# Three of eight chunks of four norms scaled on GpSimd instead of VectorE

## The chip, the cores and the metric

One Trainium2 chip, one of its cores. The time is that of one execution on the device, in microseconds, as the median of several runs. TensorE's clock has two levels, 1.2 and 2.4 GHz; the profile gives the granted one as a share of the higher. The engines are called PE (TensorE), DVE (VectorE), ACT (ScalarE), POOL (GpSimd, also called Pool) and SP (SyncE, which issues DMAs).

## The reference

One step of a two-layer decoder trunk for 1024 prompt positions and 8 single tokens (1032 columns together), model width 1024. In front of each part stands a norm: an RMSNorm in front of the cross-attention, the MLP and the second layer's mixer, and inside that mixer a LayerNorm followed by swish.

```python
def rmsnorm(x, g):
    y = x * lax.rsqrt(jnp.mean(x * x, axis=-1, keepdims=True) + EPS)
    return y * g
...
    y = jax.nn.silu(layernorm(y + b_dw, ln_g, ln_b))
    return y @ w_pw2, new_buf
...
def trunk(x, ...):
    for l in range(2):
        h = rmsnorm(x, norm_mix[l])
        x = x + mixer(h)                 # l = 0: DeltaNet and FoX heads; l = 1: Conformer module
        x = x + cross_attn(rmsnorm(x, norm_x[l]), ...)
        x = x + mlp(rmsnorm(x, norm_f[l]), l)
    return rmsnorm(x, norm_out)
```

## The kernel before, in words

Activations lie with features on the 128 partitions: a tensor of width 1024 is 8 chunks of 128x1032. Products with precision above one pass are made in three: weight and activation are each split into an upper part, rounded to the short type of TensorE, and a lower part, the rest. `product3_tile` (line 557 is its matmul) makes one output chunk from 8 input chunks, with 3 passes of 3 column groups for each, 9 matmuls in all; for the first output chunk it waits chunk by chunk for the norm's lower parts (semaphore `nm_out`).

Pool splits the weights of the product tiles in advance, two buffers deep: `split_tile` multiplies `w_raw` by ones into `w_hi` (line 304) and subtracts into `w_lo` (line 305). A split begins when TensorE has finished the tile that used the buffer before. SP loads `w_raw` when a split is done.

A norm has a number n. ScalarE squares the chunks, VectorE adds them up (line 450, where the chunk was first made by the residual addition in line 446), TensorE sums over partitions, ScalarE takes the root, VectorE the reciprocal, TensorE broadcasts it over the partitions, and ScalarE copies it out of PSUM into `rbc` (lines 397 and 399, which raises `nm_cp`). Then, for the norms whose result goes into a three-pass product (n = 2, 3, 4, 5, 7, 8):

- VectorE (`dve_scale`, line 506) makes chunk c times weight times `rbc` into one of two buffers `tt`;
- ScalarE (`act_hi`, line 411) copies it, rounded, into `h_hi`; in norm 5 it first makes swish in place (line 410);
- VectorE (`rest`, line 500) subtracts `h_hi` from it into `h_lo`, which raises `nm_out`. Before the scale of chunk c it waits for the lower part of chunk c - 2, whose buffer it takes.

Norms 3 and 8 stand in front of the two MLPs, norm 4 in front of the first product of the Conformer module (`pw1`), norm 5 is the LayerNorm with swish in front of `pw2`, and norms 2 and 7 in front of the cross-attention, where TensorE works on the memory's keys and values meanwhile. Each engine runs its own list in order; what follows on Pool behind these norms is the split of the next product's tiles (3, 8), the set-up of the convolution `pool_conformer` (4), or the load of the memory `pool_memory` (5).

Of the kernel before, what the change touches and what calls it, by code (L numbers as in the profile page):

```python
# [12 lines left out]
P = 128  # L13
D = 1024
KC = D // P
SEQ, NB = 1024, 8
T = SEQ + NB
# [9 lines left out]
FF_GROUPS = 4  # L27
ARENA = 5 * KC * T + 2688 + 6144
ARENA_BYTE = 16512

F32 = mybir.dt.float32
# [3 lines left out]
ALU = mybir.AluOpType  # L35
# [66 lines left out]
def build(nc, xT_in, memT_in, vecs_in, x_spill, wall, wallb, wgate_in, st_gconv_in, st_cconv_in, pages_in, kpool, vpool, fpool, st_gdn,  # L102
          cmk, cmv, yT, fkT, fv, flf, gdn_p, gconv, gkeep, gdn_s, cconv, ckeep, mkT, mv):
    ctx = ExitStack()
    with ctx:
# [3 lines left out]
        def sem(name):  # L109
            return ctx.enter_context(nc.semaphore(name))  # L110
# [46 lines left out]
        def v(name, c=0, n=1):  # L157
            return vec[:, VOFF[name][0] + c:VOFF[name][0] + c + n]
# [148 lines left out]
        def pool_split(pool, t0, t1):  # L307

            with S["pool"].loop((t1 - t0) // 2, 2) as i:
                for s in range(2):  # L310
                    split_tile(pool, s, i, t0)

        def split_tiles(pool, *names):
            pool_split(pool, TILE0[names[0]], TILE0[names[-1]] + dict(STREAM_B)[names[-1]])
# [19 lines left out]

        OUT0 = {n: 8 * n for n in range(10)}
        SPLIT = {2: 0, 3: 1, 4: 2, 5: 3, 7: 4, 8: 5}
        SPREAD_AT = {0: 2048, 1: 3584, 6: 3584, 2: 2048, 7: 2048}

        def bufs(n):
# [62 lines left out]
        def act_scale(act, n):  # L402

            for c in range(KC):
                act_hi(act, n, c)

        def act_hi(act, n, c):
            act.wait_ge(nm_t, 8 * SPLIT[n] + c + 1)
            if n == 5:
                S["act"].link(nc.scalar.activation(tt[:, c % 2], tt[:, c % 2], ACT.Silu, bias=v("ln_b", c)))  # L410
            nc.scalar.activation(h_hi[:, c, :], tt[:, c % 2], ACT.Copy).then_inc(nm_hi, 1)

        def act_mixed_norms(act, l, name):

# [73 lines left out]
        def dve_scale(dve, n, src, dst, width, gain):  # L488

            rbc = bufs(n)[2]  # L490
            dve.wait_ge(nm_cp, n + 1)
            if n not in SPLIT:
                for c in range(KC):
                    nc.vector.scalar_tensor_tensor(out=dst[:, c, :], in0=src[:, c, :], scalar=v(gain, c), in1=rbc[:, 0:width],
                                                   op0=ALU.mult, op1=ALU.mult).then_inc(nm_out, 1)
                return

            def rest(c):
                dve.wait_ge(nm_hi, 8 * SPLIT[n] + c + 1)
                nc.vector.tensor_tensor(h_lo[:, c, :], tt[:, c % 2], h_hi[:, c, :].bitcast(F32), ALU.subtract)\  # L500
                    .then_inc(nm_out, 1)

            for c in range(KC):
                if c >= 2:
                    dve.wait_ge(nm_out, OUT0[n] + c - 1)
                nc.vector.scalar_tensor_tensor(out=tt[:, c % 2], in0=src[:, c, :], scalar=v(gain, c), in1=rbc[:, 0:width],  # L506
                                               op0=ALU.mult, op1=ALU.mult).then_inc(nm_t, 1)
                if c:
                    rest(c - 1)
            rest(KC - 1)  # L510


        def pe_product(pe, name, pairs, src, width, wait_src):
# [94 lines left out]
        def store(pool, dst, src):  # L608
            n_stored[0] += 1
            pool.dma_start(dst, src).then_inc(stored, 16)  # L610
# [1206 lines left out]
        def pool_cross(pool, l):  # L1817

            if l == 0:
                pool_memory(pool)  # L1820
                pool_split(pool, 2, TILE0["out"] + 8)
            pool_hand_back(pool, f"mk{l}")
            if l == 0:
                pool_keep_states(pool)
            pool_hand_back(pool, f"mv{l}")
            if l == 0:
                pool.wait_ge(stored, kept["states"])
                pool.sem_inc(states_kept, 1)
            xq = TILE0[f"xq{l}"]
            pool_split(pool, xq, xq + 2)  # L1830
            pool.wait_ge(*freed(f"mv{l}", 2))
            store(pool, mkT[l].rearrange("(c p) m -> p c m", p=P), m_k)
            store(pool, mv[l].rearrange("(t p) n -> p t n", p=P), m_v)
            pool.wait_ge(nm_out, OUT0[X_NORM[l]] + 8)
            store(pool, x_spill, xT[:])
            pool_split(pool, xq + 2, xq + 8)
            xo = TILE0[f"xo{l}"]
            pool_split(pool, xo, xo + 2)
            pool.wait_ge(stored, 16 * n_stored[0])

            def key_row(b, e):
                pool.dma_start(k_ring[:, e], cmk[l, b].rearrange("a (p t) n -> p (a t) n", t=2))\
                    .then_inc(xa[f"ring{e}"], 16)

            def value_row(b):
                pool.dma_start(v_slot(b), cmv[l, b].rearrange("(p t) (a n) -> p (t a) n", t=2, a=2))\
                    .then_inc(xa[V_DONE[b][0]], 16)

            def next_key(n):
                pool.wait_ge(xa["free"], 8 * l + n - 1)  # L1850
                key_row(slice(n, n + 1), n % 2)

            for n in range(2):
                key_row(slice(n, n + 1), n)
            value_row(0)
            next_key(2)
            next_key(3)
            pool.wait_ge(xa["s"], 8 * l + 4)
            value_row(1)
            value_row(2)  # L1860
            for n in range(4, 7):
                next_key(n)
            pool.wait_ge(xa["s"], 8 * l + 8)
            value_row(3)
            v_wait(pool, l, 0)
            value_row(4)
            next_key(7)
            pool.wait_ge(xa["t"], 8 * l + 8)
            v_wait(pool, l, 1)
            value_row(7)  # L1870
            pool.wait_ge(xa["free"], 8 * l + 7)
            value_row(5)
            pool.wait_ge(xa["o"], 8 * l + 8)
            v_wait(pool, l, 2)
            value_row(6)
            pool.wait_ge(xa["pv"], 9 * l + 6)
            pool.dma_start(xT[:], x_spill).then_inc(fs["back"], 16)
            pool_split(pool, xo + 2, xo + 8)
            split_tiles(pool, f"up{l}0", f"down{l}{FF_GROUPS - 1}")

        def pe_cross(pe, l):
            mm = nc.tensor.matmul
# [258 lines left out]
        def pool_conformer(pool):  # L2141
            pool.wait_ge(nm_out, 40)
            nc.gpsimd.memset(glu[:, :, 0:CC - 1], 0.0).then_inc(cm["pad"], 1)
            pool.dma_start(d_st, st_cconv_in).then_inc(cm["st"], 16)
            w0 = VOFF["w_dw"][0] + 4 * CC
            for a in range(4):
                pool.dma_start(d_taps[32 * a:32 * a + 32].rearrange("p g c t -> p g (c t)"),
                               vecs_in[:, w0:w0 + 4 * CC].rearrange("(g p) n -> p g n", g=4)).then_inc(cm["taps"], 16)
# [205 lines left out]
        @block.gpsimd  # L2354
        def _(pool):
            S["pool"] = Steps(pool, pool_steps)
            pool_consts(pool)
            pool_fox(pool)
            store(pool, fkT.rearrange("(c p) t -> p c t", p=P), kf)
            store(pool, fv[0:SEQ, :].rearrange("(t p) n -> p t n", p=P), vf)  # L2360
            store(pool, fv[SEQ:T, :], vs[P - NB:P])
            store(pool, flf[0:SEQ, :].rearrange("(t p) n -> p t n", p=P), lf[:, 0:QT, :])
            store(pool, flf[SEQ:T, :], lf[P - NB:P, QT, :])
            pool_fox_rows(pool)
            pool_conv(pool)
            pool_key_pages(pool)
            pool.wait_ge(conv_silu, 15)

            store(pool, gkeep, st_gconv_in.rearrange("p c j b -> p c (j b)")[:, :, NB:])
            store(pool, ckeep.rearrange("p c (b j) -> p c b j", b=NB), st_cconv_in[:, :, :, 1:])  # L2370
            store(pool, gconv, c_tail)
            pool_gdn(pool)
            pool_gdn_rows(pool)
            pool.wait_ge(stored, 16 * n_stored[0])
            pool_split(pool, 0, 2)
            pool.wait_ge(cat_lo, 8)
            pool_row_states(pool)
            pool_cross(pool, 0)
            pool_split(pool, TILE0["pw1"], TILE0["pw1"] + 2)
            pool_conformer(pool)  # L2380
            pool_gates(pool)
            pool.wait_ge(cm["out"], 8)
            store(pool, cconv, d_tail)
            pool.wait_ge(nm_out, 48)
            pool_memory(pool)
            pool_split(pool, TILE0["pw2"] + 2, TILE0["pw2"] + 8)
            pool.wait_ge(stored, 16 * n_stored[0])
            pool_cross(pool, 1)
            for c in range(0, KC, 2):
                pool.wait_ge(nm_out, OUT0[9] + c + 2)  # L2390
                store(pool, yT.rearrange("p (c t) -> p c t", c=KC)[:, c:c + 2], y_out[:, c:c + 2])
            pool.wait_ge(stored, 16 * n_stored[0])
# [239 lines left out]
```

## Time and profile before

| | us |
|---|---|
| median of 3 runs | 3913.39 |
| the 3 runs | 3917.06, 3898.0, 3913.39 |
| the profiled execution, its own time | 3915.41 |
| its span, first to last instruction | 3913.7 |
| TensorE's matmuls busy in the span | 3616.3 |
| VectorE busy | 1575.9 |
| ScalarE busy | 706.2 |
| Pool busy | 1251.8 |

The mean granted clock of TensorE was 0.954. A row of a timeline gives the start in us from the span's beginning, the duration, engine, line, operation, what is written and read, and how many such instructions in a row are merged; in square brackets stands the time for which the engine had waited before it, and for whom. Matmuls are pipelined, so a row's duration overlaps the next one's; the distance of two starts is the better measure.

### The profile page before, as it was taken

The numbers are of one execution on the slowest core, as the hardware profiler recorded it, in microseconds if no ns is written. First come the engines' busy times: TensorE is split into PE (matmuls) and PEld (weight loads), VectorE is DVE, ScalarE is ACT, GpSimd is POOL, SyncE is SP. The second block draws the span as 40 slices with busy tenths as digits, with TensorE's granted clock in tenths as the row PEclk, the third lists the DMA queues.
The fourth block names the chain that finished last, engine by engine and source line by source line (L and its number), as shares of the span: only waits on it lengthen the run. The fifth ranks groups of instructions, "written<-read, shape, count | busy, mean of one in ns | idle before, by whom it ended". The sixth has DMA issues, their size and how long they took to land.

```text
span 3913.7 us, 54918 instructions
## 1 busy us (share of the span) xinstructions
PE 3616.3 (92%) x22419; PEld 3324.6 (85%) x22419; DVE 1575.9 (40%) x1570; ACT 706.2 (18%) x1032; POOL 1251.8 (32%) x654
## 2 busy tenths in 40 slices
PE   9988899899998979999999989948997989999997
PEld 7766667688898969999999989728896989999997
DVE  3045498534252152513131336984206241313142
ACT  2034322122211221201010111113113120101010
POOL 2001011223132304444444536503130434444442
PEclk9999999899799989999999999969998999999998
DMA  2000255544325241111111111511424211111111
GB/s 90 33 11 12 75 179 172 104 124 120 121 65 189 81 172 43 36 45 49 43 49 49 44 50 43 122 31 44 129 108 149 73 35 46 49 44 48 48 44 59
DMA packets 87237, 296.18 MB, mean 76 GB/s; under 512 B 10937, under 2 KB 12106, under 8 KB 80434
## 3 DMA queue, kind: packets, MB, share of 16 engines
q1 hardware_dynamic: 69906, 198.02, 17.4%
q0 software_dynamic: 17184, 95.99, 7.0%
q8 instruction: 117, 1.92, 0.2%
q14 instruction: 30, 0.25, 0.0%
HBM read 268.08 MB, written 26.94 MB: 75 GB/s over the span
## 4 chain that ended last, share of the span: by engine, by line
PE 78%; DVE 9%; issue 8%; ACT 3%; DMA 2%; POOL 1%; DVEq 0%; POOLq 0%; SPq 0%; ACTq 0%
PE ps L557 51%; PE ps L527 6%; PE ps L542 2%; PE ps L628 2%; PE ps L1429 1%; PE ps L788 1%; PE ps L1804 1%; PE ps L1422 1%; PE ps L1431 1%; PE ps L1809 1%; PE ps L807 1%; DMA w_raw<-wallb 1%; PE ps L1387 1%; DVE la L2276 1%; DVE la L506 1%
## 5 line engine op out<-in xcount | busy, mean ns | idle before, releaser
L304 POOL TENSOR_TENSOR w_hi<-w_raw,ones 128x1024 fp32r<-128x1024 f32 x192 | 466.2, 2428 | 1262.6 <-PE ps L557 1147.9
L557 PE MATMUL ps<-h_hi,w_hi 128*128 128x344 f32 x3072 | 659.6, 323 | 48.9 <-DVE h_lo L500 35.2
L557 PE MATMUL ps<-h_lo,w_hi 128*128 128x344 f32 x3072 | 655.0, 322 | 0.0
L557 PE MATMUL ps<-h_hi,w_lo 128*128 128x344 f32 x3072 | 651.2, 320 | 0.0
L557 PEld LDWEIGHTS ps<-h_hi,w_hi 128*128 128x128 f32 x3072 | 519.3, 189 | 55.4 <-issue 35.5
L305 POOL TENSOR_TENSOR w_lo<-w_raw,w_hi 128x1024 fp32r<-128x1024 f32 x192 | 553.0, 2880 | 15.1
L557 PEld LDWEIGHTS ps<-h_lo,w_hi 128*128 128x128 f32 x3072 | 523.1, 190 | 0.0
L557 PEld LDWEIGHTS ps<-h_hi,w_lo 128*128 128x128 f32 x3072 | 514.4, 189 | 0.0
L557 PE MATMUL ps<-a_lo,w_hi 128*128 128x344 f32 x1536 | 325.9, 320 | 0.0
L557 PE MATMUL ps<-a_hi,w_hi 128*128 128x344 f32 x1536 | 325.8, 320 | 0.0
L557 PE MATMUL ps<-a_hi,w_lo 128*128 128x344 f32 x1536 | 324.3, 319 | 0.0
L2104 DVE TENSOR_TENSOR la<-la 128x1032 f32<-128x1032 f32 x64 | 157.7, 2464 | 383.1 <-ACT la L2093 383.1
L557 PEld LDWEIGHTS ps<-a_lo,w_hi 128*128 128x128 f32 x1536 | 260.0, 189 | 0.0
L557 PEld LDWEIGHTS ps<-a_hi,w_hi 128*128 128x128 f32 x1536 | 258.6, 188 | 0.0
L557 PEld LDWEIGHTS ps<-a_hi,w_lo 128*128 128x128 f32 x1536 | 255.9, 188 | 0.0
L1730 DVE TENSOR_TENSOR xT<-xT,ps 128x1032 f32 x48 | 59.0, 1229 | 453.4 <-PE ps L557 453.4
L2093 ACT ACTIVATE la<-ps 128x1032 f32<-128x1032 f32 x64 | 66.3, 1036 | 963.3 <-PE ps L557 963.3
L527 PE MATMUL ps<-hT,w 128*128 128x344 f32 x768 | 227.3, 459 | 1.2 <-ACT wk L1044 1.2
L527 PEld LDWEIGHTS ps<-hT,w 128*128 128x128 f32 x768 | 148.3, 193 | 78.9 <-issue 4.8
L2276 DVE SCALAR_TENSOR_TENSOR la<-la,vec 128x1024 f32<-128x1024 f32 (+1 forms) x120 | 206.8, 1810 | 0.0
L2107 DVE TENSOR_TENSOR a_lo<-la,a_hi 128x1032 f32 x64 | 127.5, 1993 | 87.3 <-ACT a_hi L2095 87.3
L446 DVE TENSOR_TENSOR xT<-xT,ps 128x1032 f32 x32 | 39.3, 1230 | 211.7 <-PE ps L557 211.7
(445 smaller groups left out, 4181.2 us busy)
## 6 DMA issues: line engine op xcount, KB each, us to landing
w_raw<-wallb SPq DMA_DIRECT2D x224, 512.0 KB, 3.6
xT<-vpool SPq DMA_DIRECT2D x128, 256.0 KB, 2.9
xT<-kpool SPq DMA_DIRECT2D x64, 256.0 KB, 3.1
xT<-kpool POOLq DMA_DIRECT2D x64, 256.0 KB, 3.7
xT<-cmk POOLq DMA_DIRECT2D x16, 1024.0 KB, 5.2
la<-cmv POOLq DMA_DIRECT2D x14, 1024.0 KB, 7.4
w<-wall SPq DMA_DIRECT2D x13, 1024.0 KB, 5.4
x<-x_spill SPq DMA_DIRECT2D x32, 270.0 KB, 11.2
```

The lines of the kernel that those rows point to most:

```text
L304: S["pool"].link(nc.gpsimd.tensor_tensor(w_hi[:, s], w_raw[:, s], one, ALU.mult))
L305: nc.gpsimd.tensor_tensor(w_lo[:, s], w_raw[:, s], w_hi[:, s].bitcast(F32), ALU.subtract).then_inc(w_split, 1)
L446: nc.vector.tensor_tensor(at_chunk(xT, i * 4 + j), at_chunk(xT, i * 4 + j), psum_set(j % 2), ALU.add)\
L527: ins = nc.tensor.matmul(ps[:, 3 * st + n, 0:cn], w[:, s, k, o * P:(o + 1) * P], src[:, k, c0:c0 + cn], start=(k == 0), stop=(k == KC - 1))
L542: ins = nc.tensor.matmul(ps[:, 3 * st + n, 0:N3], w[:, s, k, o * P:(o + 1) * P], src[:, k, n * N3:(n + 1) * N3], start=(k == 0), stop=(k = ...
L557: ins = nc.tensor.matmul(ps[:, 3 * (j % 2) + n, 0:N3], wt[:, j % 2, k, :], src[:, k, n * N3:(n + 1) * N3], start=(k == chunks[0] and n_pas ...
L628: return nc.tensor.matmul(ps[:, V_BANK[g], 0:n], xT[:, k, at_:at_ + P], w_v1[:, k, :] if s else w[:, 0, k, :], start=(k == 0), stop=(k == ...
L1730: epilogue(dve, name, pairs, lambda i, j, st: nc.vector.tensor_tensor(at_chunk(xT, i * 4 + j), at_chunk(xT, i * 4 + j), psum_set(st), ALU. ...
L2093: nc.scalar.activation(thirds(tt[:, j % 2]), psum_set(j % 2), ACT.Relu).then_inc(psum_free, 1)
L2104: nc.vector.tensor_tensor(tt[:, j % 2], tt[:, j % 2], tt[:, j % 2], ALU.mult).then_inc(ff_sq, 1)
L2107: nc.vector.tensor_tensor(a_lo[chunk].rearrange("p a n -> p (a n)"), tt[:, j % 2], a_hi[chunk].rearrange("p a n -> p (a n)").bitcast(F32), ...
L2276: ins = vv.scalar_tensor_tensor(out=d_y[:, h] if t < CC - 1 else x[:, 0:SEQ], in0=x[:, t:t + SEQ], scalar=w_tap(c, t), in1=d_y[:, h], op0= ...
```

## The change

In the norms 3, 4, 5 and 8 the chunks 2, 4 and 6 are no longer scaled by VectorE. Pool multiplies them by `rbc` alone, into `hp`, which is the room of `h_lo` under another name and type, at the chunk's own place. ScalarE then applies the weight vector with its rounding copy (in norm 5 with its swish), and VectorE multiplies by the weight and subtracts in one instruction, in place (in norm 5 it only subtracts). Chunks 0, 1, 3, 5 and 7 go as before; VectorE scales them through the two `tt` buffers, and the lower parts are made in the order of the chunks. Norms 2 and 7 stay as they were.

```diff
+        POOLED = {n: (2, 4, 6) if n in (3, 4, 5, 8) else () for n in range(10)}
+        OWN = {n: [c for c in range(KC) if c not in POOLED[n]] for n in range(10)}
...
+        hp = at("hp", ARENA - 6144 - XW, [P, KC, T])
...
+        def scaled(n, c):
+
+            return hp[:, c, :] if c in POOLED[n] else tt[:, OWN[n].index(c) % 2]
+
         def act_hi(act, n, c):
-            act.wait_ge(nm_t, 8 * SPLIT[n] + c + 1)
+            x, pooled = scaled(n, c), c in POOLED[n]
+            if pooled:
+                act.wait_ge(nm_p, P0[n] + POOLED[n].index(c) + 1)
+            else:
+                act.wait_ge(nm_t, T0[n] + OWN[n].index(c) + 1)
+            gain = v(GAIN[n], c) if pooled else 1.0
             if n == 5:
-                S["act"].link(nc.scalar.activation(tt[:, c % 2], tt[:, c % 2], ACT.Silu, bias=v("ln_b", c)))
-            nc.scalar.activation(h_hi[:, c, :], tt[:, c % 2], ACT.Copy).then_inc(nm_hi, 1)
+                S["act"].link(nc.scalar.activation(x, x, ACT.Silu, bias=v("ln_b", c), scale=gain))
+                gain = 1.0
+            nc.scalar.activation(h_hi[:, c, :], x, ACT.Copy, scale=gain).then_inc(nm_hi, 1)
+
+        def pool_scale(pool, n, src):
+
+            pool.wait_ge(nm_cp, n + 1)
+            for c in POOLED[n]:
+                nc.gpsimd.tensor_tensor(scaled(n, c), src[:, c, :], bufs(n)[2], ALU.mult).then_inc(nm_p, 1)
...
             def rest(c):
                 dve.wait_ge(nm_hi, 8 * SPLIT[n] + c + 1)
-                nc.vector.tensor_tensor(h_lo[:, c, :], tt[:, c % 2], h_hi[:, c, :].bitcast(F32), ALU.subtract)\
-                    .then_inc(nm_out, 1)
-
-            for c in range(KC):
-                if c >= 2:
-                    dve.wait_ge(nm_out, OUT0[n] + c - 1)
-                nc.vector.scalar_tensor_tensor(out=tt[:, c % 2], in0=src[:, c, :], scalar=v(gain, c), in1=rbc[:, 0:width],
+                hi = h_hi[:, c, :].bitcast(F32)
+                if c in POOLED[n] and n != 5:
+                    ins = nc.vector.scalar_tensor_tensor(out=h_lo[:, c, :], in0=scaled(n, c), scalar=v(gain, c), in1=hi,
+                                                         op0=ALU.mult, op1=ALU.subtract)
+                else:
+                    ins = nc.vector.tensor_tensor(h_lo[:, c, :], scaled(n, c), hi, ALU.subtract)
+                ins.then_inc(nm_out, 1)
+
+            done = 0
+            for r, c in enumerate(OWN[n]):
+                if r >= 2:
+                    dve.wait_ge(nm_out, OUT0[n] + OWN[n][r - 2] + 1)
+                nc.vector.scalar_tensor_tensor(out=scaled(n, c), in0=src[:, c, :], scalar=v(gain, c), in1=rbc[:, 0:width],
                                                op0=ALU.mult, op1=ALU.mult).then_inc(nm_t, 1)
-                if c:
-                    rest(c - 1)
-            rest(KC - 1)
+                if r:
+                    for k in range(done, OWN[n][r - 1] + 1):
+                        rest(k)
+                    done = OWN[n][r - 1] + 1
+            for k in range(done, KC):
+                rest(k)
...
-            split_tiles(pool, f"up{l}0", f"down{l}{FF_GROUPS - 1}")
+            up = TILE0[f"up{l}0"]
+            pool_split(pool, up, up + 2)
+            pool_scale(pool, F_NORM[l], xT)
+            pool_split(pool, up + 2, TILE0[f"down{l}{FF_GROUPS - 1}"] + 8)
...
             pool_split(pool, TILE0["pw1"], TILE0["pw1"] + 2)
+            pool_scale(pool, 4, xT)
             pool_conformer(pool)
             pool_gates(pool)
             pool.wait_ge(cm["out"], 8)
             store(pool, cconv, d_tail)
+            pool_scale(pool, 5, glu_y)
             pool.wait_ge(nm_out, 48)
             pool_memory(pool)
```

## Rows read from the trace of the kernel before

**Rows 1.** The page's shares of the chain that ended last, by engine.

```profile
PE 78%; DVE 9%; issue 8%; ACT 3%; DMA 2%; POOL 1%; DVEq 0%; POOLq 0%; SPq 0%; ACTq 0%
```

**Rows 2.** Line 500 in the whole span: who waited for it (us, times).

```profile
  PE ps L557: 35.2, 24
```

**Rows 3.** Waits of PE in norms 3 and 5: us in total, times, longest us.

```profile
PE ps L557 <- DVE h_lo L500: 8.3, 6, 5.0
...
PE ps L557 <- DVE h_lo L500: 10.0, 6, 6.2
```

**Rows 4.** Timeline of norm 3, its beginning.

```profile
1564.85 0.17 ACT L399 ACTIVATE la<-ps 128x8 f32<-128x8 f32 x1
...
1565.06 2.50 DVE L506 SCALAR_TENSOR_TENSOR la<-xT,vec,la 128x1032 f32<-128x1032 f32 x2 [5.23 <-ACT la L399]
...
1567.48 1.23 DVE L500 TENSOR_TENSOR h_lo<-la,h_hi 128x1032 fp32r<-128x1032 f32 x1
...
1568.75 1.29 DVE L506 SCALAR_TENSOR_TENSOR la<-xT,vec,la 128x1032 f32<-128x1032 f32 x1
...
1568.86 1.20 PE L557 MATMUL ps<-h_hi,w_hi 128*128 128x344 f32 x3 [4.97 <-DVE h_lo L500]
...
1571.58 0.98 PE L557 MATMUL ps<-h_hi,w_hi 128*128 128x344 f32 x3
```

**Rows 5.** Busy us by engine (instructions), granted clock, DMA, in two stretches of norm 3.

```profile
1568.80:1571.50 2.70, 2.64 (x9) 2.67 (x10) 2.67 (x3) 1.06 (x1) 0.00 (x0) 0.50 0.00 0
...
1576.00:1586.00 10.00, 7.44 (x42) 6.59 (x43) 8.66 (x8) 3.28 (x4) 0.00 (x0) 1.00 0.00 0
```

**Rows 6.** Timeline of norm 3, its end.

```profile
1582.32 2.45 DVE L500 TENSOR_TENSOR h_lo<-la,h_hi 128x1032 fp32r<-128x1032 f32 x2
...
1583.60 0.74 PE L557 MATMUL ps<-h_hi,w_hi 128*128 128x344 f32 x3 [0.79 <-DVE h_lo L500]
...
1585.12 0.63 PE L557 MATMUL ps<-h_hi,w_hi 128*128 128x344 f32 x3
...
1586.78 2.38 POOL L304 TENSOR_TENSOR w_hi<-w_raw,ones 128x1024 fp32r<-128x1024 f32 x1 [32.65 <-PE ps L557]
```

**Rows 7.** Timeline of norm 5, beginning and end on VectorE and ScalarE.

```profile
2648.45 2.50 DVE L506 SCALAR_TENSOR_TENSOR la<-la,vec 128x1032 f32<-128x1032 f32 x2 [5.23 <-ACT la L399]
...
2649.78 1.16 ACT L410 ACTIVATE la<-la,vec 128x1032 f32<-128x1032 f32 x1
...
2651.94 1.14 ACT L410 ACTIVATE la<-la,vec 128x1032 f32<-128x1032 f32 x1
...
2669.31 1.23 DVE L500 TENSOR_TENSOR h_lo<-la,h_hi 128x1032 fp32r<-128x1032 f32 x1 [1.18 <-ACT h_hi L411]
```

**Rows 8.** Timeline of Pool in the convolution, without VectorE beside it.

```profile
2355.39 2.02 POOL L2159 TENSOR_TENSOR la<-la 128x1032 f32 x1
...
2377.03 2.41 POOL L2159 TENSOR_TENSOR la<-la 128x1032 f32 x1
```

**Rows 9.** Timeline of VectorE in the convolution, read in four short stretches.

```profile
2394.07 1.27 DVE L2276 SCALAR_TENSOR_TENSOR la<-la,vec 128x1024 f32<-128x1024 f32 x1
...
2395.27 6.75 DVE L2276 SCALAR_TENSOR_TENSOR la<-la,vec 128x1024 f32<-128x1024 f32 x2
...
2401.95 3.04 DVE L2276 SCALAR_TENSOR_TENSOR la<-la,vec 128x1024 f32<-128x1024 f32 x1
...
2404.90 1.27 DVE L2276 SCALAR_TENSOR_TENSOR la<-la,vec 128x1024 f32<-128x1024 f32 x1
```

**Rows 10.** Timeline of the end of the product in front of norm 3.

```profile
1549.36 2.35 POOL L304 TENSOR_TENSOR w_hi<-w_raw,ones 128x1024 fp32r<-128x1024 f32 x1 [5.42 <-PE ps L557]
...
1549.44 1.23 DVE L446 TENSOR_TENSOR xT<-xT,ps 128x1032 f32 x1 [7.76 <-PE ps L557]
...
1551.79 2.34 POOL L305 TENSOR_TENSOR w_lo<-w_raw,w_hi 128x1024 fp32r<-128x1024 f32 x1
...
1551.80 3.42 DVE L450 TENSOR_TENSOR la<-la 128x1032 f32<-128x1032 f32 x1 [1.13 <-ACT la L385]
```

More of the change, by code:

```diff
@@ L336, in build @@
         SPLIT = {2: 0, 3: 1, 4: 2, 5: 3, 7: 4, 8: 5}
+        POOLED = {n: (2, 4, 6) if n in (3, 4, 5, 8) else () for n in range(10)}
+        OWN = {n: [c for c in range(KC) if c not in POOLED[n]] for n in range(10)}
+        T0, P0 = {}, {}
+        for n_ in (2, 3, 4, 5, 7, 8):
+            T0[n_] = sum(len(OWN[m_]) for m_ in T0)
+            P0[n_] = sum(len(POOLED[m_]) for m_ in P0)
+        GAIN = {2: "norm_x0", 3: "norm_f0", 4: "norm_mix1", 5: "ln_g", 7: "norm_x1", 8: "norm_f1"}
+        nm_p = sem("nm_p")
+        hp = at("hp", ARENA - 6144 - XW, [P, KC, T])
         SPREAD_AT = {0: 2048, 1: 3584, 6: 3584, 2: 2048, 7: 2048}
```

## The prediction

> **What bounds the kernel now.** The page comes first. TensorE carries the chain that ended last, with 78% of it [rows 1]. So a change in the norms is worth only what it takes from or adds to TensorE's waits. The view of line 500, the subtraction that makes a norm's lower parts, shows who waits for those: TensorE's matmuls, 35.2 us in 24 waits [rows 2]. TensorE's waits inside the four norms make up that sum: 8.3 us in the norm before the first MLP, 10.0 in the one with swish, and the other two share the 16.9 that are left [rows 3]. That leaves nothing for norms 2 and 7, which the change leaves alone.
>
> The timeline of the first of the four shows what a norm looks like. The last ScalarE copy of the broadcast root ends at 1565.02; VectorE makes two scaled chunks, then the first lower part from 1567.48, and TensorE starts at 1568.86. Its first chunk lasts until 1571.58, 2.72 us [rows 4]. In that stretch the granted clock is 0.50, the lower of TensorE's two levels (1.2 GHz); some us later it is 1.00 (2.4 GHz) [rows 5]. From then on VectorE paces it: a scale of 1.29 us and a subtraction of 1.23 us per chunk, 16 instructions from 1565.06 to 1584.77 (the last two start at 1582.32 and take 2.45), so 19.7 us [rows 4, 6], 2.5 us a chunk, while TensorE needs 1.52 us for one at full clock (1583.60 to 1585.12) and waits 0.79 us in front of most [rows 6]. Its last chunk begins 0.35 us behind the last lower part. Pool does nothing meanwhile: its next split waits 32.65 us for TensorE and begins at 1586.78 [rows 6]. That is the room which the change uses.
>
> **How much there is to win.** At most the waits between the chunks: 8.3 less the first wait of 5.0 leaves 3.3 us, in the swish norm 10.0 less 6.2 leaves 3.8 [rows 3]. Taken another way, with weight loads that start late included: from the second chunk's start at 1571.58 to the last one's at 1585.12 are 13.5 us for six chunks [rows 4, 6], and six chunks at 1.52 us are 9.1, so 4.4 us a norm and 18 us for four is the ceiling. That is under 0.5% of the run (19.6 us), which is about what a measurement of this kernel can tell from no change. The first wait stays: chunks 0 and 1 are still VectorE's.
>
> **What the change removes.** Three scales per norm on VectorE: 3 x 1.29 = 3.9 us [rows 4]. Three of its subtractions now carry a multiplication: a scale takes 0.06 us more than a subtraction [rows 4], so 0.2 us come back (not in the swish norm). Net 3.7 us of VectorE's 19.7. ScalarE's rounding of a pooled chunk gets a factor from the weight vector; ScalarE's swish with a vector operand takes 1.16 us [rows 7], and I cost the factor at nothing: even at that length ScalarE has over 1 us free in a chunk's 2.5, which is its cover; without it, the three passes could cost at most 3 x 1.16 us a norm, and in the swish norm, where the cover is small, the factor goes into a pass that has a vector operand already.
>
> **What it adds: three multiplications on Pool, 128x1032, two inputs in SBUF.** Running alone such an instruction took 2.02 us once and 2.41 us once [rows 8]. They start when the broadcast root is there, that is at the same moment as VectorE's scales, and whether both run at once decides the case. The convolution shows it. VectorE's chain of line 2276, also with two SBUF inputs, has instructions of 1.27 us, 1.20 apart (2394.07, then 2395.27). While Pool works on its own two-input instructions, two of them take from 2395.27 to 2401.95, 3.34 us each, and the next one 2.95 us (to 2404.90) [rows 9]. 3.34 less 1.20 is 2.14, just Pool's instruction. So the two engines take turns, and each turn of Pool costs VectorE 2.14 us. The end of the product in front of the first norm shows the same for a plain two-input addition: VectorE's sum of squares begins with Pool's instruction of 2.34 us at 1551.8 and takes 3.42 us, while the residual addition 2.4 us earlier, with one input in PSUM, keeps its 1.23 us beside Pool [rows 10]. All VectorE instructions of the changed loop have two inputs in SBUF (chunk and root; scaled chunk and upper part). They are of the kind that waits.
>
> The Trainium skill says this outright ("SBUF — State Buffer", section "SBUF: two separate sides"): the port pair that VectorE shares with GpSimd is an exclusive lock, held by whichever starts first for its whole instruction, also against a VectorE instruction with two SBUF inputs. By that rule each turn would cost Pool's full unhindered duration of 2.02 to 2.41 us in place of 2.14, and the four norms would come out 9 to 14 us slower; the trace agrees with the lock.
>
> **The sum for one norm.** Pool's three turns cost 3 x 2.14 = 6.4 us, VectorE saves 3.7: its last lower part is 2.7 us later, about 22.4 us after the first scale where it was 19.7. The order of turns does not matter, since Pool's three fall early and the sum of what both do is the same. It matters for the first chunk, which comes 4.3 to 6.4 us later, but TensorE then gets chunks at the old pace and its end is set by the end of the row. There the last four lower parts now follow each other about 1.25 us apart and TensorE at up to 1.52 us becomes the limit: it begins its last chunk up to 3 x 0.27 + 0.06 = 0.87 us behind the last part, where it was 0.35. I take 0.3 us for it. Together +3.0 us in each of three norms.
>
> In the swish norm ScalarE has two passes per chunk, 2.16 us apart (2649.78 to 2651.94) [rows 7], and cannot begin chunk 3 until VectorE's third scale is through. In front of that end lie three scales and a subtraction (about 5.0 us) and Pool's three turns (6.4): 11.4 us. Then five ScalarE pairs, 10.8, and the last subtraction, 1.2, with a handover of 0.1: 23.5 us. Before it was from 2648.45 to 2670.54, 22.1 us [rows 7]. So +1.4 us; the saved scales are not felt there, because ScalarE sets the pace.
>
> Sum: 3 x 3.0 + 1.4 = 10.4 us. Bounds from the rows: a turn of 2.95 - 1.20 = 1.75 us [rows 9] gives 3 x 1.9 + 0.2 = 6 us; one of 2.41 [rows 8] gives 3 x 3.8 + 2.2 = 14 us. I take 2.14, seen twice running and in the sum of squares too, 3.42 - 1.23 = 2.19 [rows 10].
>
> **Waits that are new.** ScalarE waits for Pool's count in front of chunks 2, 4 and 6; behind it stand the later roundings, for which VectorE's subtractions wait. With Pool's turns over by about 10 us after the root and chunk 4 wanted later, they cost nothing more; if Pool started late, chunk 2 would hold everything. In Pool's queue the split of tile 2 of the next product, the convolution's set-up and the load of the memory now stand behind the multiplications. The split is released only when TensorE has finished a whole tile, at 1586.78 before [rows 6], 21.7 us after the first scale and so over 11 us behind Pool's last turn; the other two wait, as before, for the norm's eighth lower part, so they move with it. SP's queue is untouched. After each norm TensorE bounds again, so what is lost there is not made up.
>
> The profiled execution took 3915.41 us for a span of 3913.7; the median shown is 3913.39. On the former the sum gives 3925.8, on the median 3923.8. I say 3924.
>
> **Rivals.** (1) Pool and VectorE do not hinder each other here, and the change does what its words say. For it: the residual addition beside Pool [rows 10]; against it: that one reads PSUM, and the chain of line 2276 does not escape [rows 9]. VectorE would then end 3.7 us earlier, TensorE 3.3; the swish norm would be held by ScalarE's 8 pairs (1.3 + 17.3 + 1.2 = 19.8, 2.3 us less). 3 x 3.3 + 2.3 = 12 us less: 3901. Chance 0.08.
>
> (2) Slower beyond measure: TensorE stays at its lower clock through the first tile of each norm. It begins each norm there (0.50 [rows 5]), about 10.1 us after the first scale (6.4 of Pool and 3.7 of VectorE). Eight chunks at 2.72 us end at 31.9 us, against 24.5 in my sum: +7.4 in three norms, +6.9 in the fourth, some 29 us more: 3953. Against it: chunks come every 2.5 us or faster once Pool is through, and at that pace the clock rose in the trace of before. It decides from about 2.3 us a norm, that is two of the last four chunks at the low clock. With gaps from a Pool turn between the first and second chunk it is likelier. Chance, with part of that price, 0.12.
>
> (3) Pool's turns are costlier than seen, because the three follow each other without a wait and VectorE loses its place between them as well: from a turn of 2.9 us on, 3 x 5.3 + 4 = 20 us. Nothing in [rows 9] shows it, Pool's longest instruction alone is 2.41. Chance 0.04.
>
> **How the numbers follow.** My own case has 0.76 and 3919 to 3928, with the spread of runs (3898 to 3917) some 8 us more on either side. Rival 1 takes in 3901, rival 2 up to 3953. The range from 3905 to 3940 leaves out most of rival 1 and the upper half of rival 2, and some scatter. Faster by over 0.5% needs more than the ceiling of 18 us: 0.03. Slower: most of rivals 2 and 3, and a little of my own case by scatter: 0.17. Within 0.5%: 0.80.
>
> **What the profile would show.** Right: line 506's and 500's instructions stretched to about 3.4 us while Pool's three multiplications run, and 1.2 to 1.3 us after them; the first matmul behind a norm 4 to 6 us later; the last chunk some 3 us later; line 557's waits for the lower parts up to about 50 us or more. Wrong: VectorE keeping 1.29 us beside Pool (rival 1), or the granted clock at 0.50 for chunks 3 to 7 (rival 2).

## The result, and the profile after

The changed kernel takes 3922.97 us (median of 13 runs, 3919.79 to 3929.3), the kernel before 3913.39 (13 runs beside it). The ratio is 1.0028, with a 95% interval from 1.0019 to 1.0037: slower by some 11 us (7 to 14 by the interval), within the bound that the prediction called no change, and on the side that it named (3924, a ratio of 1.0027).

TensorE waits more for the lower parts, as the page's group and the view of the subtraction line show (it is line 530 now, where it was 500 in [rows 2]; line 591 is the product, 557 before):

```profile
L591 PE MATMUL ps<-h_hi,w_hi 128*128 128x344 f32 x3072 | 660.1, 324 | 59.3 <-DVE h_lo L530 45.4
```

```profile
  PE ps L591: 45.4, 6
```

35.2 us of such waits in 24 pieces [rows 2] became 45.4 in 6. The lower parts of the pooled chunks in norms 3, 4 and 8 are made in line 527; no matmul waited for one of those. The timeline of norm 3 says why the waits are fewer and longer; it answers to [rows 4, 6].

```profile
1554.03 0.21 DVE L481 RECIPROCAL small<-small 128x9 f32<-128x9 f32 x1 [4.40 <-ACT small L399]
...
1559.26 0.17 ACT L408 ACTIVATE la<-ps 128x8 f32<-128x8 f32 x1
1559.46 6.79 DVE L537 SCALAR_TENSOR_TENSOR la<-xT,vec,la 128x1032 f32<-128x1032 f32 x2 [5.22 <-ACT la L408]
1559.51 8.97 POOL L436 TENSOR_TENSOR hp<-xT,la 128x1032 f32<-128x1032 f32 x3 [7.67 <-ACT la L408]
...
1566.18 3.39 DVE L530 TENSOR_TENSOR h_lo<-la,h_hi 128x1032 fp32r<-128x1032 f32 x1
...
1569.72 1.20 PE L591 MATMUL ps<-h_hi,w_hi 128*128 128x344 f32 x3 [11.42 <-DVE h_lo L530]
...
1572.44 1.06 PE L591 MATMUL ps<-h_hi,w_hi 128*128 128x344 f32 x3
...
1575.02 0.99 PE L591 MATMUL ps<-h_hi,w_hi 128*128 128x344 f32 x3
...
1576.97 1.29 DVE L527 SCALAR_TENSOR_TENSOR h_lo<-hp,vec,h_hi 128x1032 fp32r<-128x1032 f32 x1
...
1578.31 0.73 PE L591 MATMUL ps<-h_hi,w_hi 128*128 128x344 f32 x3
...
1580.52 1.23 DVE L530 TENSOR_TENSOR h_lo<-la,h_hi 128x1032 fp32r<-128x1032 f32 x1
...
1582.67 0.63 PE L591 MATMUL ps<-h_hi,w_hi 128*128 128x344 f32 x3
...
1584.29 1.03 ACT L2130 ACTIVATE la<-ps 128x1032 f32<-128x1032 f32 x1 [6.13 <-PE ps L591]
```

Both engines start within 0.05 us of each other. Pool's three multiplications (line 436) take 8.97 us together; beside them VectorE's two scales take 6.79 where they took 2.50, and the first lower part 3.39 where it took 1.23. TensorE begins 11.42 us after its last work, 10.3 us behind the root copy's end at 1559.43 (before 3.84), and then its matmuls have no recorded wait: the eight chunks begin at 1569.72, 1572.44, 1575.02 and so on to 1582.67. Only the fifth begins close behind its lower part, at 1578.31 for 1578.26 (1576.97 + 1.29). The last lower part ends at 1581.75 (1580.52 + 1.23), so the last chunk begins 0.92 us behind it, where it was 0.35. From the first scale to the end of the last lower part it is 22.3 us, where it was 19.7.

The granted clock in three stretches (columns as in [rows 5]; the clock is the number behind the five engines) is at the lower level, 0.50, for two whole chunks now:

```profile
1569.70:1575.10 5.40, 5.38 (x19) 5.40 (x20) 5.36 (x5) 3.80 (x4) 0.00 (x0) 0.50 0.01 3
1577.50:1584.00 6.50, 6.50 (x42) 6.27 (x41) 4.25 (x4) 0.66 (x1) 0.00 (x0) 1.00 0.00 0
```

```profile
1575.10:1577.50 2.40, 2.40 (x15) 2.40 (x14) 2.36 (x3) 0.83 (x2) 0.00 (x0) 0.86 0.00 0
```

Norm 5, against [rows 7], first VectorE and then ScalarE:

```profile
2649.00 4.62 DVE L537 SCALAR_TENSOR_TENSOR la<-la,vec 128x1032 f32<-128x1032 f32 x2 [5.11 <-ACT la L408]
2653.54 3.39 DVE L530 TENSOR_TENSOR h_lo<-la,h_hi 128x1032 fp32r<-128x1032 f32 x1
2656.97 3.29 DVE L537 SCALAR_TENSOR_TENSOR la<-la,vec 128x1032 f32<-128x1032 f32 x1
...
2671.35 1.23 DVE L530 TENSOR_TENSOR h_lo<-la,h_hi 128x1032 fp32r<-128x1032 f32 x1 [0.91 <-ACT h_hi L430]
```

```profile
2660.30 1.16 ACT L428 ACTIVATE la<-la,vec 128x1032 f32<-128x1032 f32 x1 [2.16 <-DVE la L537]
2661.49 1.06 ACT L430 ACTIVATE h_hi<-la 128x1032 fp32r<-128x1032 f32 x1
2662.46 1.23 ACT L428 ACTIVATE hp<-hp,vec 128x1032 f32<-128x1032 f32 x1
```

VectorE's third scale ends at 2660.26, 11.3 us after the first one began; ScalarE's swish of chunk 3 begins at 2660.30, and from there a pair comes every 2.2 us (2660.30, 2662.46). The last lower part ends at 2672.58, 23.6 us behind the first scale, where it was 22.1.

**One measure for all kernels.** The spans of the two profiled executions differ by 4.4 us only (3918.1 and 3913.7), because parts that are the same in both differ from run to run: the root of norm 3 is copied by 1559.43 in one and by 1565.02 in the other [rows 4], 5.6 us earlier. So the stretch from the end of a norm's reciprocal to the first eviction of the product behind it is what I compare; in the changed kernel's norm 3 that is 1554.24 (1554.03 + 0.21) to 1584.29, 30.05 us. The kernel before has it from 1559.83 to 1586.73, 26.9 us:

```profile
1559.61 0.22 DVE L456 RECIPROCAL small<-small 128x9 f32<-128x9 f32 x1 [4.39 <-ACT small L390]
...
1586.73 1.04 ACT L2093 ACTIVATE la<-ps 128x1032 f32<-128x1032 f32 x1 [3.23 <-PE ps L557]
```

All times in the table are read so, in us behind the end of the reciprocal. In norm 5 the eviction is VectorE's residual addition. In norm 4 the time is that of ScalarE's table load, which stands right in front of the eviction and waits for the product in its place:

```profile
2338.26 1.28 ACT L2217 ACT_TABLE_LOAD   x1 [3.45 <-PE ps L557]
```

The last column is the sum of the four evictions less that of the kernel before. Each row is one profiled execution. Its norms 3, 4 and 8 are a repetition of a kind: their differences from before agree within 0.1 us in every kernel except e2 and e5, where they lie up to 0.35 us apart.

| kernel | norm 3: first lower part | norm 3: eighth lower part | eviction, norm 3 | norm 4 | norm 5 | norm 8 | sum |
|---|---|---|---|---|---|---|---|
| before | 8.89 | 24.94 | 26.91 | 27.11 | 29.18 | 26.90 | |
| changed | 15.33 | 27.51 | 30.05 | 30.25 | 30.56 | 30.07 | +10.8 |
| e1, one chunk on Pool | 11.08 | 25.87 | 27.82 | 27.99 | 29.49 | 27.84 | +3.0 |
| e2, Pool late | 8.88 | 27.45 | 31.15 | 31.01 | 32.58 | 31.12 | +15.8 |
| e3, root in PSUM | 11.06 | 24.09 | 26.66 | 26.84 | 27.10 | 26.64 | -2.9 |
| e4, Pool copies | 11.36 | 23.54 | 26.09 | 26.27 | 28.09 | 26.10 | -3.6 |
| e5, before with root in PSUM | 7.39 | 23.42 | 25.41 | 25.93 | 28.06 | 25.74 | -5.0 |
| e6, e3 with one chunk | 8.87 | 23.64 | 25.60 | 25.79 | 28.54 | 25.63 | -4.5 |
| e7, mixed | 7.75 | 23.77 | 25.74 | 25.92 | 27.23 | 25.74 | -5.5 |

The changed kernel's +10.8 us agrees with the ratio's 11 us (0.0028 x 3913), and with its interval of 7 to 14.

### The profile page after: what moved, and what is told of

Read it like the earlier page. It is cut to its first block, busy times and chain, and to the rows that moved or that the text cites. A ratio compares the mean times of both kernels' runs of the same rounds, so it can differ in the third digit from the quotient of the medians.

```text
span 3918.1 us, 54914 instructions
## 1 busy us (share of the span) xinstructions
PE 3613.1 (92%) x22419; PEld 3326.9 (85%) x22419; DVE 1583.8 (40%) x1558; ACT 705.4 (18%) x1032; POOL 1290.4 (33%) x666
## 4 chain that ended last, share of the span: by engine, by line
PE 78%; DVE 8%; issue 7%; ACT 3%; DMA 2%; POOL 1%; DVEq 0%; SPq 0%; POOLq 0%; ACTq 0%
PE ps L591 51%; PE ps L561 6%; PE ps L576 2%; PE ps L662 2%; PE ps L1463 1%; PE ps L1838 1%; PE ps L822 1%; PE ps L1456 1%; PE ps L841 1%; PE ps L1843 1%; PE ps L1465 1%; DMA w_raw<-wallb 1%; PE ps L1421 1%; DVE la L2313 1%; PE ps L832 1%
## 5 line engine op out<-in xcount | busy, mean ns | idle before, releaser
L591 PE MATMUL ps<-h_hi,w_hi 128*128 128x344 f32 x3072 | 660.1, 324 | 59.3 <-DVE h_lo L530 45.4
```

The costliest lines, as they stand in the source:

```text
L591: ins = nc.tensor.matmul(ps[:, 3 * (j % 2) + n, 0:N3], wt[:, j % 2, k, :], src[:, k, n * N3:(n + 1) * N3], start=(k == chunks[0] and n_pas ...
```

## The experiments

**e1: one chunk instead of three.**

```diff
-        POOLED = {n: (2, 4, 6) if n in (3, 4, 5, 8) else () for n in range(10)}
+        POOLED = {n: (4,) if n in (3, 4, 5, 8) else () for n in range(10)}
```

> One chunk (4) of each of the four norms goes to Pool instead of three. Measure: the stretch from the end of the norm's reciprocal to the first eviction of the next product's first tile; before 26.9, 27.1, 29.2, 26.9 us in norms 3, 4, 5, 8, with three chunks on Pool 30.1, 30.3, 30.6, 30.1. Turns theory (Pool's and VectorE's instructions with two SBUF inputs run one after the other): one turn of 2.14 us less one scale of 1.23: about 0.9 us over before in each norm, 27.8, 28.0, 30.1, 27.8, some 3.6 us in all. Rival, a fixed price of handing over to Pool (ScalarE and VectorE wait for it once, however many chunks): as with three chunks, 30 us.

One execution took 3897.86 us, which lies beside a spread of 3899 to 3922 for the kernel before and says little; in its profile the root of norm 3 is copied by 1547.37, 17.7 us earlier than before, in front of all that was changed. The stretches speak: 27.82, 27.99, 29.49 and 27.84 us, 0.9 us over before in three norms and 0.3 in norm 5, where I had expected 0.9 too. In norm 5 ScalarE sets the pace, and its waits for VectorE's scales there rose only from 1.6 us before to 2.0; in e6, further down, they are 1.2 (the three kernels in this order):

```profile
ACT la L410 <- DVE la L506: 1.6, 6, 0.5
...
ACT la L428 <- DVE la L537: 2.0, 4, 1.1
...
ACT la L428 <- DVE la L539: 1.2, 3, 0.5
```

In the other norms the price grows with the count of chunks, 0.9 for one and 3.1 for three, so a fixed price for handing over to Pool is out. VectorE's first instructions in norm 3, two scales and two lower parts:

```profile
1547.40 4.69 DVE L537 SCALAR_TENSOR_TENSOR la<-xT,vec,la 128x1032 f32<-128x1032 f32 x2 [5.22 <-ACT la L408]
1552.03 1.23 DVE L530 TENSOR_TENSOR h_lo<-la,h_hi 128x1032 fp32r<-128x1032 f32 x1
1553.29 1.29 DVE L537 SCALAR_TENSOR_TENSOR la<-xT,vec,la 128x1032 f32<-128x1032 f32 x1
1554.50 1.23 DVE L530 TENSOR_TENSOR h_lo<-la,h_hi 128x1032 fp32r<-128x1032 f32 x1
```

Only the first two, 4.69 us in place of 2.50, feel the one multiplication: 2.19 us lost for 1.23 saved.

**e2: the same three turns, but behind the first lower part.**

```diff
         def pool_scale(pool, n, src):
 
-            pool.wait_ge(nm_cp, n + 1)
+            pool.wait_ge(nm_out, OUT0[n] + 1)
```

> As the changed kernel, but Pool begins its three multiplications only when the norm's first lower part is made, so that TensorE's first chunk comes as early as before. Turns theory in the form that the prediction used (the sum of VectorE's and Pool's turns sets the end, the order does not matter): first matmul 9.0 us behind the reciprocal as before, eighth lower part at 27.5 and first eviction at 30 to 31 as in the changed kernel; time 3923, same as changed. Rival, suggested by the changed kernel's trace, in which TensorE waits once and then runs through: the late first chunk sets the end; then the eviction comes at 27 to 28 us and the time is near before, 3914.

Ratio to before 1.003 (1.002 to 1.0039), 3926.16 us: as slow as the changed kernel, or a little slower. The eighth lower part ends at 27.45 us, as in the changed kernel (27.51): the place of the turns does not matter to VectorE's row. The rival, as it was put, falls: with the first chunk at 8.88 us the eviction comes 1.1 us later still, not 2 to 3 us earlier. But e2 only moves the gap, from in front of the first chunk to behind it, so it does not say what an early first chunk would be worth with the others close behind. TensorE's waits and its clock:

```profile
1567.69 1.20 PE L591 MATMUL ps<-h_hi,w_hi 128*128 128x344 f32 x3 [4.97 <-DVE h_lo L530]
...
1574.45 1.23 PE L591 MATMUL ps<-h_hi,w_hi 128*128 128x344 f32 x3 [3.84 <-DVE h_lo L530]
...
1578.99 1.23 PE L591 MATMUL ps<-h_hi,w_hi 128*128 128x344 f32 x3 [1.59 <-DVE h_lo L527]
```

```profile
1567.70:1577.50 9.80, 5.86 (x18) 4.97 (x18) 9.76 (x3) 3.31 (x3) 8.94 (x3) 0.50 0.01 2
...
1577.50:1581.00 3.50, 2.01 (x7) 2.02 (x8) 3.46 (x4) 2.11 (x2) 0.00 (x0) 0.50 0.00 0
1581.00:1584.00 3.00, 3.00 (x14) 3.00 (x13) 3.00 (x4) 1.06 (x1) 0.00 (x0) 0.60 0.00 0
1584.00:1588.00 4.00, 4.00 (x27) 4.00 (x26) 2.10 (x2) 0.00 (x0) 0.00 (x0) 1.00 0.00 0
```

After one chunk it waits 3.84 us for the second and 1.59 us for the third, and the clock is still at 0.50 up to 1581.0 and 0.60 to 1584.0, up to 16 us after the first matmul, where in the changed kernel it was at 1.00 from 1577.5, 8 us after it. From the third chunk on TensorE has no wait, and its last chunk begins at 1588.19, 2.1 us behind the last lower part (1586.10). The third chunk begins 20.3 us behind the reciprocal's end (1558.65), earlier than in the changed kernel (20.8), so what comes later is TensorE's own work, at the lower clock. This is the second rival's mechanism, at a price of 0.8 to 2.0 us a norm over the changed kernel, not 7. The four stretches of this one profile add up to 15.8 us over before, the ratio to 12 (8 to 15).

**e3: VectorE's scales read the root in PSUM.**

```diff
-        SPREAD_AT = {0: 2048, 1: 3584, 6: 3584, 2: 2048, 7: 2048}
+        SPREAD_AT = {0: 2048, 1: 3584, 6: 3584, 2: 2048, 7: 2048, 3: 1536, 4: 1536, 5: 1536, 8: 1536}
...
             rbc = bufs(n)[2]
+            if n in (3, 4, 5, 8):
+                rbc = psf[:, SPREAD_AT[n]:SPREAD_AT[n] + T]
```

> As the changed kernel, but VectorE's five scales read the broadcast root where TensorE put it, in PSUM (in banks 3 to 5 for these norms), and not ScalarE's copy; they start at the same moment as before. So they have one SBUF input. Turns theory: scales no longer take turns with Pool, only the eight lower parts do: scales at 1.29 us beside Pool's multiplications, eighth lower part about 24.2 us behind the reciprocal (27.5 in the changed kernel), first eviction about 26.7, and in norm 5 about 27 against 30.6; time about 3910. Rival, Pool's work or its handing over is slow by itself: scales and lower parts keep 3.4 us beside Pool, eviction at 30 us, time 3923.

Ratio to before 0.9985 (0.9973 to 0.9998), 3908.71 us: 14 us below the changed kernel by the medians, 17 by the two ratios, by a change of one operand's place. VectorE and Pool in norm 3:

```profile
1563.22 2.49 DVE L539 SCALAR_TENSOR_TENSOR la<-xT,vec,ps 128x1032 f32<-128x1032 f32 x2 [5.22 <-ACT la L408]
1565.64 3.41 DVE L532 TENSOR_TENSOR h_lo<-la,h_hi 128x1032 fp32r<-128x1032 f32 x1
1569.09 1.29 DVE L539 SCALAR_TENSOR_TENSOR la<-xT,vec,ps 128x1032 f32<-128x1032 f32 x1
1570.29 2.10 DVE L532 TENSOR_TENSOR h_lo<-la,h_hi 128x1032 fp32r<-128x1032 f32 x1
```

```profile
1563.27 8.05 POOL L436 TENSOR_TENSOR hp<-xT,la 128x1032 f32<-128x1032 f32 x3 [7.67 <-ACT la L408]
```

The two scales take 2.49 us beside Pool's multiplications, as if alone, and Pool's three take 8.05 in place of 8.97. The first lower part, with two inputs in SBUF, still waits a whole turn, 3.41 us, and the second a part of one, 2.10. These lower parts read neither the root nor a chunk that Pool reads or writes, so it is not a shared operand that they wait for. All four stretches came out within 0.15 us of what was expected.

**e4: Pool copies.**

```diff
-                nc.gpsimd.tensor_tensor(scaled(n, c), src[:, c, :], bufs(n)[2], ALU.mult).then_inc(nm_p, 1)
+                nc.gpsimd.tensor_copy(scaled(n, c), src[:, c, :]).then_inc(nm_p, 1)
```

> As the changed kernel, but Pool only copies chunks 2, 4 and 6 (one SBUF input) and leaves the multiplication by the broadcast root out; everything else is as in the changed kernel. Turns theory with turns for any Pool instruction that reads SBUF: three turns of about 1.05 us less 3.7 us saved: eviction about 26.8 us behind the reciprocal, the first two scales at 2.3 us instead of 3.4. If only Pool's two-input instructions take turns: scales at 1.29 us, eviction at about 24 us. If handing over to Pool is the price: 30 us.

One execution took 3914.55 us. VectorE and Pool in norm 3:

```profile
1565.02 4.15 DVE L537 SCALAR_TENSOR_TENSOR la<-xT,vec,la 128x1032 f32<-128x1032 f32 x2 [5.23 <-ACT la L408]
1569.09 2.06 DVE L530 TENSOR_TENSOR h_lo<-la,h_hi 128x1032 fp32r<-128x1032 f32 x1
```

```profile
1565.05 5.03 POOL L436 COPY hp<-xT 128x1032 f32<-128x1032 f32 x3 [7.67 <-ACT la L408]
```

```profile
L436 POOL COPY hp<-xT x9: 1042/2041/2052, 1565.0 to 3145.2; 128x1032 f32<-128x1032 f32 x9
```

The two scales take 4.15 us and the lower part 2.06: a one-input instruction of Pool takes turns too, of 0.83 us (2.06 less 1.23), where its shortest record is 1.04 us. The stretch was 26.09 us, 0.7 less than I had expected by turns of 1.05. So the price follows the length of Pool's instruction: 3 x 2.15 us with the multiplications (see below), about 3 x 0.83 with copies, and the eighth lower part comes at 27.51 and 23.54. In both cases a turn costs VectorE 0.2 us less than Pool's shortest record (2.36 and 1.04).

**e5: the kernel before, with the root in PSUM.**

```diff
             act.wait_ge(nm_bc, n + 1)
+            if n in (3, 4, 5, 8):
+                act.sem_inc(nm_cp, 1)
+                return
...
             rbc = bufs(n)[2]
-            dve.wait_ge(nm_cp, n + 1)
+            if n in (3, 4, 5, 8):
+                rbc = psf[:, SPREAD_AT[n]:SPREAD_AT[n] + T]
+            dve.wait_ge(nm_bc if n in (3, 4, 5, 8) else nm_cp, n + 1)
```

The banks are those of e3.

> The kernel before, nothing on Pool, but VectorE's scales in norms 3, 4, 5 and 8 read the broadcast root in PSUM as soon as TensorE has spread it, and ScalarE no longer copies it there. Turns theory: Pool is idle here, so there is nothing to free; the scales keep 1.29 us and the whole row begins 1.13 us earlier: first eviction 25.8, 26.0, 28.1, 25.8 us behind the reciprocal (before 26.9, 27.1, 29.2, 26.9), 4.5 us in all, time 3910 for 3915 before. Rival, reading PSUM is itself the gain of the kernel with the root in PSUM: scales or lower parts below 1.2 us and evictions near 24 us, time below 3905.

Ratio 0.9988 (0.998 to 0.9997), 3909.09 us. The stretches are 1.1 to 1.2 us shorter than before, about the length of ScalarE's copy, and 1.5 in norm 3, where VectorE's first scale came 0.4 us earlier than in the others; the row itself keeps its length (from 2298.85, a scale every 2.47 us):

```profile
2298.85 2.49 DVE L511 SCALAR_TENSOR_TENSOR la<-xT,vec,ps 128x1032 f32<-128x1032 f32 x2 [4.10 <-PE ps L370]
...
2302.54 1.29 DVE L511 SCALAR_TENSOR_TENSOR la<-xT,vec,ps 128x1032 f32<-128x1032 f32 x1
...
2305.01 1.29 DVE L511 SCALAR_TENSOR_TENSOR la<-xT,vec,ps 128x1032 f32<-128x1032 f32 x1
```

Without Pool beside it, reading PSUM makes a scale no faster. So what e3 won over the changed kernel it won from the turns.

**e6: e3 with one chunk on Pool.** The edits of e1 and e3 together.

> The changed kernel with one chunk (4) on Pool and VectorE's scales reading the root in PSUM, from the same moment as before. Turns theory: Pool's one multiplication (5.3 to 7.65 us behind the reciprocal) falls beside the first two scales, which need no turn, and is over when the first lower part wants one; so the chunk saves its whole scale of 1.23 us: first lower part at 8.9, eighth at 23.7, first eviction 25.6, 25.8, about 27.5, 25.6 us, some 5.5 us less than before in all, time 3909 to 3910. Rival, each chunk given to Pool costs VectorE some 0.9 us in any case: eviction 27.8 us and time 3917.

Ratio 0.999 (0.9979 to 1.0), 3908.93 us. The first lower part ends at 8.87 us as before, the eighth at 23.64, the whole scale earlier: Pool's one multiplication lies beside the first two scales and costs VectorE nothing.

```profile
1561.05 2.49 DVE L539 SCALAR_TENSOR_TENSOR la<-xT,vec,ps 128x1032 f32<-128x1032 f32 x2 [5.22 <-ACT la L408]
1563.47 1.23 DVE L532 TENSOR_TENSOR h_lo<-la,h_hi 128x1032 fp32r<-128x1032 f32 x1
```

```profile
1561.09 2.37 POOL L436 TENSOR_TENSOR hp<-xT,la 128x1032 f32<-128x1032 f32 x1 [7.67 <-ACT la L408]
```

Norm 5 came out at 28.54 us where I expected 27.5: it won 0.6 us and not 1.7. ScalarE, which sets the pace there, still waits 1.2 us for VectorE's scales, where it waited 1.6 before (the lines under e1).

**e7: what was best in each norm.** The edits of e5 in norms 3, 4 and 8, those of e3 in norm 5, `POOLED` only there.

> What each norm did best so far: in norms 3, 4 and 8 nothing on Pool and VectorE's scales read the root in PSUM as soon as it is spread; in norm 5, where ScalarE has two passes a chunk, three chunks on Pool and the root in PSUM for VectorE's scales. Turns theory, from the two kernels' own stretches: first eviction 25.8, 26.0, 27.1, 25.8 us behind the reciprocal, 5 to 6 us less than before in all, ratio 0.9985 or so. Rival, the stretches do not add up in the whole run (what is won comes back in a later wait): same as before.

Ratio 0.9986 (0.9975 to 0.9997), 3908.7 us. The stretches are as expected and the sum of -5.5 us is found again in the whole run (0.0014 x 3914 = 5.5). By the interval it beats the kernel before, by 1 to 10 us, and by more the changed one; e3, e5 and e6 can't be told from it by the whole run.

## Why the prediction was right

- **The ceiling and who waits.** That only what reaches TensorE counts held: the four stretches up to a product's first eviction account for the whole run's change, +10.8 us for 11 here and -5.5 for -5.5 in e7, and in the other runs with a ratio their sum lies within its interval, but for e2's 15.8 us just above 15. The ceiling of 18 us was not put to the test. It was counted from the second chunk on, and what e5 won it won in front of the first, by leaving out ScalarE's copy.
- **The turns.** Three turns of 2.14 us were the main term. VectorE's first two scales and first lower part took 6.79 + 3.39 us, less the overlap of starts: the third scale begins at 1569.61 where, by the pace of [rows 4], it would be 3.69 us behind the first, at 1563.15. That is 6.4 to 6.5 us for three turns, 2.15 each. e3 shows the cause by taking one of the two SBUF inputs away (e5: without Pool that wins nothing for a scale), e4 by shortening Pool's instruction, e1 by their number.
- **The row's end.** Predicted 2.7 us later, measured 2.57 (27.51 less 24.94).
- **The last chunk.** I took 0.3 us for TensorE becoming the limit at the end; from the eighth lower part to the eviction it is 2.54 us where it was 1.97, so 0.57. The estimate's bound (0.87 us behind the last part) was the better value: 0.92 was measured.
- **Norms 3, 4, 8 and 5.** Predicted +3.0 and +1.4; measured +3.1, +3.1, +3.2 and +1.4. The sum, 10.4 predicted, is 10.8. In the first three two small misses partly cancel: the row ends 0.1 us sooner than the sum had it, and TensorE's end comes 0.3 us later. That the whole run came out 1 us beside 3924 is partly luck: its interval alone would fit anything from 7 to 14 us; it is the stretches that bear the terms out.
- **"TensorE then gets chunks at the old pace and its end is set by the end of the row."** Only half right. In three norms TensorE's matmuls had no wait behind the first chunk; TensorE began so late, and ran so long at the lower clock, that it was busy to the end. It met the row once, at the fifth chunk, 0.05 us behind its lower part; the two limits lie that close together, so the number was not hurt. In e2, with the first chunk early, TensorE is again busy to the end, from the third chunk on, and its end comes 3.7 us behind the row's (31.15 and 27.45): an early first chunk is no gain while the second comes 6.8 us behind it.
- **The rivals.** Independence of the two engines fell with the first row of the changed kernel. The low clock through the first tile came in part: 5.4 us at 0.50 in the changed kernel, some 13 in e2, with 0.8 to 2.0 us a norm as its price there. Costlier turns did not come.

## What to carry to other kernels

Before a chunk of an elementwise chain is given to Pool to relieve VectorE, look in the trace for an instruction of the same kind beside a Pool instruction. If the two take turns, count the turn against what is saved: here a chunk that saves 1.23 us of VectorE costs it 2.15, and three chunks cost more than one. Taking one operand of VectorE's instruction from PSUM, where TensorE had put it anyway, undid that (e3). Without Pool, and without the copy that this makes superfluous, it won 5.0 us by the stretches (e5), against 2.9 and 4.5 with Pool (e3, e6); the whole runs can't tell the three apart.

## What the runs showed of the hardware that was not expected

In norm 3 VectorE's scale is recorded from 1559.46 and Pool's multiplication from 1559.51, and yet Pool's first one takes 2.36 us, as long as beside VectorE's scales from PSUM (2.37 in e6), and VectorE's 3.49: by the view of line 436 (count, then shortest, median and longest in ns, and the first and last start), norm 3's and 8's take 2.355 us at the least and 3.347 at the median.

```profile
L436 POOL TENSOR_TENSOR hp<-xT,la x6: 2355/3347/3350, 1559.5 to 3149.1; 128x1032 f32<-128x1032 f32 x6
...
L436 POOL TENSOR_TENSOR hp<-la x3: 3365/3371/3467, 2649.1 to 2655.8; 128x1032 f32<-128x1032 f32 x3
```

A recorded start is not yet the moment at which the turn is taken; in norm 5, with VectorE recorded from 2649.00 and Pool from 2649.1, it was VectorE that went first: its two scales took 4.62 us (2.50 in [rows 7]), and of Pool's three none took less than 3.365. So three turns lie in front of the end of norm 3's first lower part and two in front of norm 5's, whose third turn falls on the third scale (3.29 us). Why Pool went first in one norm and VectorE in the other is open. So is whether the order moves the row's end: ScalarE sets the end of norm 5, and no kernel here was profiled with both orders in the same norm.
